# Recurrent mixer on one core: masks by gram kind, half of the normalising between state updates, chunk outputs alternating, first mixes in slices

## The edit

- GpSimd masks one kind of gram for all 16 heads and one half of the tokens in each operation: 6 operations instead of 16, `G_AK` first. The value products wait for `G_AK` alone, the outputs for their own kinds.
- `normalise` is split in `centre`, `variance` and the rest. For the first half, the first two run between `take_sa(2)` and `grow(2)`, the rest after `take_sa(3)`.
- `y_from_values` does both chunks of a half in turn, head by head, and so does the last `y_from_state`.
- The token difference and the first two mixes are made in eight slices; the low-rank products take each slice as it comes.

```diff
-                for n in range(GRAMS):
-                    pool.wait_ge(gram_taken, n + 1)
-                    s = unit_heads(n)
-                    nc.gpsimd.tensor_tensor(s, s, mask[:, :, :].unsqueeze(2).to_broadcast([P, 3, 2, CH]),
-                                            ALU.mult).then_inc(gram_ready, 1)
+                for kind in (G_AK, G_QK, G_QB):
+                    for tc in range(TC):
+                        if kind == G_AK:
+                            pool.wait_ge(gram_taken, 8 * (tc + 1))
+                        s = gram[:, kind, tc, :, :]
+                        nc.gpsimd.tensor_tensor(s, s, mask[:, kind, :].unsqueeze(1).to_broadcast([P, RH, CH]),
+                                                ALU.mult).then_inc(gram_ready[kind], 1)
...
                 pe.wait_ge(lora_in, 64)
+                for w, m, ready, out in ((w_la, MIX_W, w_mixed, c.banks[0:LORA, 4, 0:T]),
+                                         (a_la, MIX_A, a_mixed, c.banks[LORA:P, 5, 0:T])):
+                    for q in range(KC):
+                        pe.wait_ge(ready, q + 1)
+                        ins = nc.tensor.matmul(out, w[:, q, :], xs[m][:, q, :], start=q == 0, stop=q == KC - 1)
+                    ins.then_inc(la_done, 1)
                 pe.wait_ge(mixed, 1)
-                low_rank(w_la, MIX_W, c.banks[0:LORA, 4, 0:T]).then_inc(la_done, 1)
-                pe.wait_ge(mixed, 2)
-                low_rank(a_la, MIX_A, c.banks[LORA:P, 5, 0:T]).then_inc(la_done, 1)
...
-                pe.wait_ge(gram_ready, GRAMS)
+                pe.wait_ge(gram_ready[G_AK], TC)
...
-                def y_from_values(n):
-                    tc, j = divmod(n, J)
+                def y_from_values(tc):
+                    pe.wait_ge(gram_ready[G_QK], tc + 1)
                     for h in range(RH):
-                        nc.tensor.matmul(c.banks[rows_of(j), Y_B[2 * tc + h % 2], (h // 2) * HD:(h // 2 + 1) * HD],
-                                         gram[rows_of(j), G_QK, tc, h, :], v[rows_of(j), tc, at_head(h)],
-                                         start=h < 2, stop=False, skip_group_check=True)
+                        for j in range(J):
+                            nc.tensor.matmul(c.banks[rows_of(j), Y_B[2 * tc + h % 2], (h // 2) * HD:(h // 2 + 1) * HD],
+                                             gram[rows_of(j), G_QK, tc, h, :], v[rows_of(j), tc, at_head(h)],
+                                             start=h < 2, stop=False, skip_group_check=True)
...
-                y_from_state(2)
-                y_from_state(3).then_inc(y_done, 1)
+                y_from_state(2, 3).then_inc(y_done, 1)
...
-                vec.tensor_tensor(xx[:, :, 1:T], c.xT[:, :, 0:T - 1], c.xT[:, :, 1:T], ALU.subtract)
-                chain(dve, vec.tensor_scalar(xx[:, :, 0:1], c.xT[:, :, 0:1], -1.0, None, ALU.mult))
...
-                mix(MIX_W)
-                mix(MIX_A)
+                vec.tensor_scalar(xx[:, :, 0:1], c.xT[:, :, 0:1], -1.0, None, ALU.mult).then_inc(shifted, 1)
+                for q in range(KC + 1):
+                    if q < KC:
+                        vec.tensor_tensor(xx[:, q, 1:T], c.xT[:, q, 0:T - 1], c.xT[:, q, 1:T],
+                                          ALU.subtract).then_inc(shifted, 1)
+                    if q:
+                        dve.wait_ge(shifted, q + 1)
+                        mix_slice(MIX_W, q - 1).then_inc(w_mixed, 1)
+                for q in range(KC):
+                    mix_slice(MIX_A, q).then_inc(a_mixed, 1)
                 dve.wait_ge(la_done, 1)
                 mix(MIX_K)
...
                 take_sa(2)
+                centre(0)
+                variance(0)
                 grow(2)
                 take_sa(3)
-                for tc in range(TC):
-                    normalise(tc)
+                normalise(0)
+                centre(1)
+                variance(1)
+                normalise(1)
```

More of the change, by code:

```diff
@@ L1764, in rwkv_stage @@
         last_w = sb("last_w", [P, RP, NCH])
-        moments = sb("moments", [P, 2, RH])
+        moments = sb("moments", [P, 4, RH])
         mask = sb("mask", [P, 3, CH])
@@ L1773, in rwkv_stage @@
         rows_in = sem("rows_in")
-        mixed = sem("mixed")
+        shifted, w_mixed, a_mixed, mixed = (sem(n) for n in ("shifted", "w_mixed", "a_mixed", "mixed"))
         la_done, hid_w, hid_a, hid_g, lb_done = (sem(n) for n in ("la_done", "hid_w", "hid_a", "hid_g", "lb_done"))
@@ L1785, in rwkv_stage @@
         prod_ready, bonus_done, bonus_taken = sem("prod_ready"), sem("bonus_done"), sem("bonus_taken")
-        gram_done, gram_taken, gram_ready = sem("gram_done"), sem("gram_taken"), sem("gram_ready")
+        gram_done, gram_taken = sem("gram_done"), sem("gram_taken")
+        gram_ready = [sem(f"{n}_ready") for n in ("qb", "ak", "qk")]
         tok_done, tok_taken = sem("tok_done"), sem("tok_taken")
@@ L1932, in _ @@
                 pe.wait_ge(lora_in, 64)
+                for w, m, ready, out in ((w_la, MIX_W, w_mixed, c.banks[0:LORA, 4, 0:T]),
[4 more added lines that the diff above has]
+                    ins.then_inc(la_done, 1)
                 pe.wait_ge(mixed, 1)
-                low_rank(w_la, MIX_W, c.banks[0:LORA, 4, 0:T]).then_inc(la_done, 1)
-                pe.wait_ge(mixed, 2)
-                low_rank(a_la, MIX_A, c.banks[LORA:P, 5, 0:T]).then_inc(la_done, 1)
-                pe.wait_ge(mixed, 3)
                 pe.wait_ge(k_in[0], 16)
@@ L1942, in _ @@
                     second_rank(0, BANKS_W_LB[b], b)
-                pe.wait_ge(mixed, 4)
+                pe.wait_ge(mixed, 2)
                 pe.wait_ge(gate_in, 32)
@@ L1969, in _ @@
                         [ar[:, q, 0, :] for q in range(KC)]).then_inc(ss_done, 1)
-                pe.wait_ge(mixed, 5)
+                pe.wait_ge(mixed, 3)
                 pe.wait_ge(r_in[0], 16)
@@ L1997, in _ @@
                 to_features(w_r, MIX_R, BANKS_R[3], 3, r_done)
-                pe.wait_ge(mixed, 6)
+                pe.wait_ge(mixed, 4)
                 for i in range(2 * TC):
@@ L2114, in _ @@
                     ins.then_inc(pt_done, 1)
-                def y_from_values(n):
-                    tc, j = divmod(n, J)
+                def y_from_values(tc):
+                    pe.wait_ge(gram_ready[G_QK], tc + 1)
                     for h in range(RH):
-                        nc.tensor.matmul(c.banks[rows_of(j), Y_B[2 * tc + h % 2], (h // 2) * HD:(h // 2 + 1) * HD],
-                                         gram[rows_of(j), G_QK, tc, h, :], v[rows_of(j), tc, at_head(h)],
-                                         start=h < 2, stop=False, skip_group_check=True)
+                        for j in range(J):
+                            nc.tensor.matmul(c.banks[rows_of(j), Y_B[2 * tc + h % 2], (h // 2) * HD:(h // 2 + 1) * HD],
+                                             gram[rows_of(j), G_QK, tc, h, :], v[rows_of(j), tc, at_head(h)],
+                                             start=h < 2, stop=False, skip_group_check=True)
                 def y_from_sa(n):
                     tc, j = divmod(n, J)
+                    pe.wait_ge(gram_ready[G_QB], tc + 1)
                     for h in range(RH):
@@ L2130, in y_from_sa, with y_from_state @@
                     return ins
-                def y_from_state(n):
-                    tc, j = divmod(n, J)
+                def y_from_state(*chunks):
                     for h in range(RH):
[L2135 to L2139, removed]
+                        for n in chunks:
+                            tc, j = divmod(n, J)
+                            ins = nc.tensor.matmul(
+                                c.banks[rows_of(j), Y_B[2 * tc + h % 2], (h // 2) * HD:(h // 2 + 1) * HD],
+                                ar[part(h), h // 2, 1, n * CH:(n + 1) * CH],
+                                states[part(h), n, (h // 2) * HD:(h // 2 + 1) * HD], start=False, stop=True,
+                                skip_group_check=True)
                     return ins
@@ L2193, in _ @@
                 y_from_values(0)
-                y_from_values(1)
                 y_from_sa(0)
@@ L2201, in _ @@
                 y_from_state(1).then_inc(y_done, 1)
-                y_from_values(2)
-                y_from_values(3)
+                y_from_values(1)
                 sa_from_state(2)
@@ L2322, in _, with mix_slice @@
                 dve.wait_ge(norm.by_dve, 4)
-                vec.tensor_tensor(xx[:, :, 1:T], c.xT[:, :, 0:T - 1], c.xT[:, :, 1:T], ALU.subtract)
-                chain(dve, vec.tensor_scalar(xx[:, :, 0:1], c.xT[:, :, 0:1], -1.0, None, ALU.mult))
+                def mix_slice(m, q):
+                    return vec.scalar_tensor_tensor(xs[m][:, q, :], xx[:, q, :], c.col("mu", m * KC + q),
+                                                    c.xT[:, q, :], ALU.mult, ALU.add)
                 def mix(m):
                     for q in range(KC):
```

(20 more changed lines are left out.)

## What the kernel has to compute

```python
xx = jnp.pad(h, ((0, 0), (1, 0), (0, 0)))[:, :-1] - h
xs = h[None] + xx[None] * mu[:, None, None, :]
rkv = jnp.einsum('pbtd,pde->pbte', xs[:3], w_rkv)
log_w = -jax.nn.softplus(-(w0 + jnp.tanh(xw @ w_la) @ w_lb)) - 0.5
a = jax.nn.sigmoid(a0 + (xa @ a_la) @ a_lb)
...
def step(S, inp):
    r_t, w_t, k_t, v_t, kk_t, kka_t = inp
    sa = jnp.einsum('bhvk,bhk->bhv', S, -kk_t)
    S = (S * w_t[:, :, None, :] + sa[..., None] * kka_t[:, :, None, :]
         + v_t[..., None] * k_t[:, :, None, :])
    y = jnp.einsum('bhvk,bhk->bhv', S, r_t)
    return S, y
...
mu_y = jnp.mean(y, axis=-1, keepdims=True)
var_y = jnp.mean(jnp.square(y - mu_y), axis=-1, keepdims=True)
y = ((y - mu_y) * lax.rsqrt(var_y + GN_EPS)).reshape(bsz, seq, d)
y = y * ln_g.astype(f32) + ln_b.astype(f32)
y = (y + bonus.reshape(bsz, seq, d)) * g.astype(f32)
return y.astype(h.dtype) @ w_o, v_first
```

## The kernel as it stood

| what | us |
|---|---|
| time, median of 3 runs | 2105.11 (2103.39 to 2107.65) |
| profiled execution: its time / its span | 2103.96 / 2102.2 |
| TensorE busy over the span | 1847.8 (88%) |
| VectorE / ScalarE / GpSimd busy | 798.6 / 511.9 / 126.1 |
| the mixer stage in the trace | from 1622.1 to 1890.1 |
| first mixes (VectorE) | 1634.01 to 1642.83 |
| masks (GpSimd, 16 operations) | 1759.82 to 1781.16 |
| end of the solve (VectorE) | 1774.84 |
| loads of the solved blocks, issue to landing, median | 3.6 |
| first product that joins the blocks | 1787.38 |
| centre and variance of the first half | 1840.46 to 1845.63 |
| projection of the two halves (TensorE) | 1856.76 to 1872.2, 1873.80 to 1887.8 |

### One profiled run, no edit

One profiled execution on the slowest core, in us unless ns is written; L12 is line 12 of the kernel. 1 busy time (PEld: TensorE's weight loads), 2 busy tenths in 40 slices (PEclk: granted clock), 3 DMA queues, 4 the chain that ended last, 5 costly groups with the idle time before them and its releaser, 6 DMA issues. The chain is left out here.

```text
span 2102.2 us, 29089 instructions
## 1 busy us (share of the span) xinstructions
PE 1847.8 (88%) x11574; PEld 1142.8 (54%) x11574; DVE 798.6 (38%) x1507; ACT 511.9 (24%) x805; POOL 126.1 (6%) x115
## 2 busy tenths in 40 slices
PE   6888599998889888888889789988998898979996
PEld 5675433333333333333333247977997675948996
DVE  7953421111111111111111226656554647346554
ACT  4421201111011110111101005534452313205542
POOL 3401130000000000000000000000000104300000
PEclk9968699999999999999999989999999999989998
DMA  7120679999999999999999636428441431108430
GB/s 276 41 111 1 266 315 429 428 428 429 429 429 428 429 428 428 429 428 428 429 429 429 292 126 260 180 80 319 161 160 29 176 101 52 72 4 316 175 145 31
DMA packets 98353, 554.20 MB, mean 264 GB/s; under 512 B 17473, under 2 KB 19522, under 8 KB 72850
## 3 DMA queue, kind: packets, MB, share of 16 engines
q1 hardware_dynamic: 98290, 553.33, 64.7%
HBM read 551.21 MB, written 2.10 MB: 263 GB/s over the span
## 5 line engine op out<-in xcount | busy, mean ns | idle before, releaser
L1009 PE MATMUL banks<-ring,xsT 128*64 128x512 f32 x2048 | 457.9, 597 | 43.5 <-DMA ring<-in_w_up 42.6
L1009 PEld LDWEIGHTS banks<-ring,xsT 128*64 128x64 f32 x2048 | 142.7, 137 | 352.7 <-issue 265.2
L1108 DVE TENSOR_SCALAR glu<-banks 128x512 f32<-128x512 f32 x32 | 22.1, 692 | 663.9 <-PE banks L1016 663.9
L1045 PE MATMUL banks<-ring,hT 128*64 128x512 f32 x1024 | 228.5, 599 | 22.0 <-ACT hT L1064 22.0
L1045 PEld LDWEIGHTS banks<-ring,hT 128*64 128x64 f32 x1024 | 70.9, 137 | 157.4 <-issue 129.3
L1546 PE MATMUL banks<-f_xT_hi,f_w_hi 128*128 128x256 f32 x512 | 146.2, 286 | 7.3 <-ACTq L1590 7.3
L1546 PE MATMUL banks<-f_xT_hi,f_w_lo 128*128 128x256 f32 x512 | 146.3, 286 | 0.0
L1546 PE MATMUL banks<-f_xT_lo,f_w_hi 128*128 128x256 f32 x512 | 146.3, 286 | 0.0
L221 PE MATMUL banks<-w_arena 128*128 128x256 f32 (+2 forms) x432 | 127.6, 459 | 11.0 <-DVE w_arena L2329 7.5
L1060 ACT ACTIVATE sig<-glu 128x512 f32<-128x512 f32 x32 | 20.1, 629 | 480.3 <-DVE glu L1108 480.3
L221 PEld LDWEIGHTS banks<-w_arena 128*128 128x128 f32 (+1 forms) x432 | 82.1, 193 | 54.3 <-issue 40.6
(11 more groups left out here) (387 smaller groups left out, 2741.9 us busy)
## 6 DMA issues: line engine op xcount, KB each, us to landing
ring<-in_w_up SPq DMA_DIRECT2D x128, 2048.0 KB, 24.7
ring<-in_w_down SPq DMA_DIRECT2D x64, 2048.0 KB, 20.3
ring<-in_ffn_w SPq DMA_DIRECT2D x32, 2048.0 KB, 8.5
ring<-in_sgu_in SPq DMA_DIRECT2D x8, 2048.0 KB, 7.6
m_raw<-in_w_in SPq DMA_DIRECT2D x7, 2048.0 KB, 10.0
w_arena<-in_w_rkv SPq DMA_DIRECT2D x6, 2048.0 KB, 12.3
ring<-in_sgu_out SPq DMA_DIRECT2D x4, 2048.0 KB, 7.4
ring<-in_w_out SPq DMA_DIRECT2D x1, 4096.0 KB, 16.3
```

Of the source, the lines that this page charges most:

```text
L1009: ins = nc.tensor.matmul(c.banks[CAP * h:CAP * (h + 1), bank, :], xsT[:, k, :], up_slot[k // 2][:, o:o + BANK], start=k == 0, stop=False)
L1045: ins = nc.tensor.matmul(c.banks[CAP * h:CAP * (h + 1), DOWN, :], hT[:, at:at + CAP], down_slot[half][:, o:o + BANK], start=k == 0, stop=k ...
L1108: v.tensor_scalar(glu[:, :], c.banks[:, GLU, :], LIMIT, None, ALU.min).then_inc(glu_ready, 1)
```

## Forecast, written ahead of the run

The mixer stage's chain, from VectorE to TensorE, through the solve and back, was taken as the bound, every microsecond saved there coming off the end. 2.1 + 3.9 + 3.0 + 0.9 + 1.0 = 10.9 us gave 2094.2 us, range 2089.5 to 2099.5.

## Measured

The kernel needs nearly the same time, 0.41% less.

The kernel takes 2096.87 us after the change (median of 6 runs) against 2104.95 us before (median of 6). One of the six runs after the change took 2792.53 us at a granted clock of 0.638, and the ratio leaves it out. That ratio is 0.9959, interval 0.9946 to 0.9971: 8.6 us less, between 6.1 and 11.4. The two medians as they stand differ by 8.1 us. The profiled execution has a span of 2094.8 us against 2102.2.

The account below looks back on a forecast made before the run.

Parts of the forecast that it names:

- the first mixes: Start of the mixer stage: slices let the first low-rank product run beside the mixes, so the key mix begins 2.1 us sooner.
- the masks: Before the value products: TensorE's 7.49 us wait goes, but the inverse's return from DRAM limits the gain to 3.9 us.
- the centring: Normalising: centring and variance (5.2 us) leave the tail, delaying the last update by about 4.4; transposes begin 0.9 us earlier.
- the 1.0 us of clock: Before the projection's transposes: 6.06 us of idle shrinks to about 2, which may spare 1 us of low clock.
- Alternating outputs: Output products ahead of a state update: alternating chunks saves 1.5 us in each of two groups, 3.0 us.
- the merged last products from the state: Last state outputs, both chunks in turn: said to lie behind VectorE, with no saving counted.
- the ways to the other side: Full 5.2 us update delay with low clock, slower GpSimd masks, no gain from alternating: about 2110 us; slower given 0.03.

## Looking back

### Why the prediction was right in size, and which of its steps were off

Forecast were 2094.2 us and a gain of 10.9 us; measured were 2096.87 us and a gain of 8.6 us (interval 6.1 to 11.4). The main cause of the gain is that TensorE's chain got shorter in three places: 2.8 us up to its first large product, 2.2 us up to the joining of the solved blocks, and 3.6 us from the first state product to the transposes of the projection, together 8.5. In the one trace of the kernel after, 1.1 us ahead of the mixes and 1.2 us in the projection, both on unchanged code, take some of that back: its mixer stage is 6.1 us shorter (261.88 against 268.01 us). So it is chance that the three places add up to nearly the measured 8.6. Putting single parts back lengthened the stretch on which they act by 3.0 us (mixes), 4.0 us (outputs), 2.5 us (masks) and 0.55 us (centring); the stage as a whole, with what its unchanged stretches do from trace to trace, grew by 3.0, 3.2, 1.65 and 1.0 us.

That the forecast came so near was in part luck: of its terms the first mixes were 0.7 us too small, the masks 1.7 and the centring 0.35 too large, and the 1.0 us of clock did not come at all.

- **First mixes, forecast 2.1 us:** slices were to let the first low-rank product run beside the mixes. TensorE's first large product starts 12.39 us after the token difference instead of 15.17, 2.8 us sooner; with whole mixes put back alone it was 15.37 again. Reason right, size low by 0.7. VectorE's 3.03 us of waiting for the low-rank product are gone, and the slices cost the rest, 0.25 us, not the 0.6 that was put in (and 3.03 less 0.6 would already be 2.4).
- **Masks, forecast 3.9 us of the 7.49 us wait.** That the trip of the solved blocks through DRAM would end the gain was right: TensorE now idles 7.62 us until those loads land. The term was too large. The joining starts 2.8 us sooner after the solve's end, and the solve itself ends 0.6 us later after the first large product, which leaves 2.2. Two things were missed. The new masks, 1,024 elements long, slow the last solve products (2.76 us against 2.38 for 961 elements; 1.82 with GpSimd idle). And the store took 4.27 us to the issue of the loads where 2.69 was read off the trace before. The Trainium skill, "SBUF — State Buffer", section "SBUF: two separate sides", says that VectorE operations with two inputs in SBUF and GpSimd operations that read SBUF take turns at one pair of ports, each for the whole instruction; by that rule longer masks hold VectorE up longer, and the order of these three durations agrees.
- **Alternating outputs, forecast 3.0 us,** 1.5 us for each of two groups ahead of a state update. 58 records took 1.85 us where 58 took 3.36, just that. The 0.03 us for a record was read off the value products, whose row before gives 5.44 us for 128 records, 0.043, with the granted clock at 0.50 over the first 3 us; 2.03 us for 63 records is 0.032. With the centring put back late, so in the old order of the normalising, the way from the first state product to the transposes was 3.0 us shorter than before (33.51 against 36.52). With the old order of the outputs put back alone it grew by 4.0 us (36.99 against 32.96), 3.4 of them in the two groups. The forecast left out the merged last products from the state as hidden behind VectorE. That held in the old order of the normalising. In the new one VectorE wants them at once, and 0.6 us show.
- **Early centring, forecast 0.9 us net.** The tail lost the 5.2 us forecast (11.6 us from the last sum to the transposes became 6.4). The delay of the last update was 4.65 us instead of 4.4: against the kernel with the centring put back late, the way from the first state product to the last sum grew from 21.88 to 26.53 us. Net it is 0.55 us; four traces with the same products there agree within 0.24.
- **Clock, forecast 1.0 us to the good: the step that failed.** The forecast looked at the idle time before the projection, which shrinks, and not at the 2.92 us that the delayed update leaves ahead of the last product from the state; it had that idle and its low clock only among the ways to the other side, which came true to this extent. There the granted clock falls to 0.51, half speed (1.2 GHz), and that product takes 3.25 us instead of 1.9 before. With six products put into that idle time the clock stayed at 1.00 some 4 us further into the updates, the product took 2.22 us and the stretch was 1.0 us shorter. The first projection did not get shorter either: 16.81 us against 15.43. Its length differs from kernel to kernel without a pattern in the idle time ahead of it (16.82 us with the centring late and 7.05 us of idle before the transposes, 15.50 with the old outputs and no idle). With only the masks or only the mixes put back, and the same products in the same order from the first state product on, it was 15.58 and 15.64 us, so these 1.4 us can't be put down to the change. The Trainium skill, "TensorE: Matmul & The Clock Gate", section "What's actually happening", says that the number of slow products at the start of one and the same kernel varies from run to run; the length of this projection varies too, from 15.4 to 16.8 us in the eight traces.

What stays open is the store of the solved blocks. It took 2.6 to 2.8 us from its issue to that of the loads in four traces and 3.9 to 5.1 us in four others. All four long stores belong to kernels with the new masks, and both kernels with the old masks have a short one; but the kernel with six products put into TensorE's idle time and the one with the later masks held back have the new first masks and a short store too, and the first of these has the code of the kernel after up to this point. These two ran on another chip than the kernels with one part put back, so the chip isn't ruled out as a cause. In the long stores almost all bytes move in the first 2 us, and then a few packets follow one at a time, at some 20 GB/s. What holds them up was not found, so 1.6 us of the masks' shortfall have no shown cause.

### What to carry to other kernels

When a wait on one engine is taken away, look up when the next thing that the consumer needs arrives: here 7.49 us of waiting were worth 2.8, as the solved blocks came back from DRAM only then, and 2.2 with the slower solve beside the new masks counted in. Work moved into another engine's gap costs its own length there less the gap, and if it leaves TensorE idle in turn, look at the clock of the products behind it: here 2.92 us of idle were followed by 0.51, and filling them gave 1.0 us back. For parts of 1 to 3 us in a kernel of 2,100, measure the stretch between two fixed events in the trace; the whole kernel's time spreads by more than that.

### What the hardware showed that was not expected

- Matmuls of 64 rows by 64 columns that alternate between the two halves of the output partitions took 2.03 us for 63 records, against 3.54 us for 61 in order of chunks. At a granted clock of 0.50 it is 1.98 against 3.32 us for 64 records: there, too, the order alone gives 1.3 us, and neither order is slower than at 1.00.
- A VectorE product of 961 elements in the solve took 1.82, 2.38 or 2.76 us by what GpSimd did beside it, and a mask of 1,024 elements on GpSimd 2.3 us with the solve over and 3.6 on average in the three that began during it. Both engines lose in such an overlap.
- A 512 KB store took 2.6 us in one trace and 5.1 us in another, the same instruction in the same place with other masks on GpSimd, and 2.77 and 4.27 us in two kernels that don't differ up to it.
